# Index scores and key selection moved into the first input projection, page reads to Pool, convolution sums to DVE

**Trace summary.** The page is one execution under the profiler, slowest core; times in us unless marked ns, Lnnn a source line. Parts: engine busy times, 40 slices in busy tenths (PEclk is TensorE's granted clock), DMA queues, the critical chain, the costliest instruction groups (busy, mean ns, idle before and its releaser), DMA issues. The chain is left out here.

```text
span 1819.9 us, 31477 instructions
## 1 busy us (share of the span) xinstructions
PE 1644.9 (90%) x12463; PEld 1517.7 (83%) x12465; DVE 772.4 (42%) x1473; ACT 649.1 (36%) x1282; POOL 296.7 (16%) x362
## 2 busy tenths in 40 slices
PE   7997188989999989989984899998798999998997
PEld 6996056989999989979974677776597999998996
DVE  3413974453333323445426664443445333322335
ACT  3523453242222212245526565554324222222212
POOL 1000721510000002210024333331051000000210
PEclk9999588989999999989996899998898999999998
DMA  5331201223323233213343121001322223223221
GB/s 150 82 91 46 56 1 47 70 61 90 88 84 92 69 102 90 75 35 82 93 119 96 47 62 77 2 1 35 106 70 59 86 87 92 81 81 96 80 79 49
DMA packets 253291, 132.43 MB, mean 73 GB/s; under 512 B 45142, under 2 KB 252106, under 8 KB 253002
## 3 DMA queue, kind: packets, MB, share of 16 engines
q1 hardware_dynamic: 251402, 127.39, 24.6%
q0 software_dynamic: 1792, 3.76, 0.7%
HBM read 124.81 MB, written 10.43 MB: 74 GB/s over the span
## 5 line engine op out<-in xcount | busy, mean ns | idle before, releaser
L227 PE MATMUL ps<-x_hi,w_hi 128*128 128x272 f32 x2224 | 464.0, 290 | 10.2 <-DVE w_lo L242 5.9
L231 PE MATMUL ps<-x_hi,w_lo 128*128 128x272 f32 x2224 | 462.1, 289 | 0.0
L229 PE MATMUL ps<-x_lo,w_hi 128*128 128x272 f32 x2224 | 460.6, 289 | 0.0
L237 ACT ACTIVATE w_hi<-w_raw 128x1024 fp32r<-128x1024 f32 (+1 forms) x179 | 199.6, 1115 | 579.1 <-PE ps L231 573.7
L244 DVE TENSOR_TENSOR w_lo<-w_raw,w_hi 128x1024 fp32r<-128x1024 f32 (+1 forms) x167 | 223.5, 1339 | 393.0 <-ACT w_hi L237 393.0
L227 PEld LDWEIGHTS ps<-x_hi,w_hi 128*128 128x128 f32 x2224 | 351.7, 189 | 12.5 <-DVEq L736 4.8
L229 PEld LDWEIGHTS ps<-x_lo,w_hi 128*128 128x128 f32 x2224 | 351.6, 190 | 0.0
L231 PEld LDWEIGHTS ps<-x_hi,w_lo 128*128 128x128 f32 x2224 | 349.1, 190 | 0.0
L227 PE MATMUL ps<-h_hi,w_hi 128*128 128x272 f32 x704 | 147.9, 292 | 9.6 <-DVEq L952 9.6
L231 PE MATMUL ps<-h_hi,w_lo 128*128 128x272 f32 x704 | 147.1, 291 | 0.0
L229 PE MATMUL ps<-h_lo,w_hi 128*128 128x272 f32 x704 | 146.6, 290 | 0.0
(11 more groups left out here) (451 smaller groups left out, 2357.3 us busy)
## 6 DMA issues: line engine op xcount, KB each, us to landing
w_raw<-in_ffn_w_gate SPq DMA_DIRECT2D x44, 512.0 KB, 3.6
w_raw<-in_ffn_w_up SPq DMA_DIRECT2D x44, 512.0 KB, 3.7
w_raw<-in_ffn_w_down SPq DMA_DIRECT2D x32, 704.0 KB, 4.5
w_raw<-in_ab_w_in SPq DMA_DIRECT2D x17, 512.0 KB, 3.9
w_raw<-in_c_w_in SPq DMA_DIRECT2D x13, 512.0 KB, 3.6
w_raw<-in_c_w_in SPq DMA_DIRECT2D x16, 256.0 KB, 3.3
w_raw<-in_c_w_out SPq DMA_DIRECT2D x32, 128.0 KB, 2.8
w_raw<-in_ab_w_in SPq DMA_DIRECT2D x10, 256.0 KB, 4.9
```

Of the source, the lines that this page charges most:

```text
L227: pe.matmul(out, c.w_hi[:, slot, k, :], x_hi[:, k0 + k, cols], start=first, stop=False)
L229: pe.matmul(out, c.w_hi[:, slot, k, :], x_lo[:, k0 + k, cols], start=False, stop=False)
L231: last = pe.matmul(out, c.w_lo[:, slot, k, :], x_hi[:, k0 + k, cols], start=False, stop=end)
L237: return act.activation(c.w_hi[:, slot, 0:kt, :], c.w_raw[:, slot, 0:kt, :], ACT.Copy, scale=scale)
```

**Starting point.**

| What | us |
|---|---|
| Median of 3 runs | 1823.46 (1821.39 to 1830.19) |
| The profiled execution | 1821.68, span 1819.9 |
| First input projection | 0 to 160.8 of the span |
| Rows stage | 160.8 to 168.7 |
| Preparing stage | 168.7 to 231.9 |
| In it, DVE's selection rounds | 180.5 to 228.0 |
| In it, the last convolution step on Pool | ends 217.1 |
| TensorE busy over the span | 1644.9 (90%) |

**Computes.**

```python
def dsa_block(q, iq, iw, pos, k_all, v_all, ik_all, topk):
    ...
    logits = jnp.einsum('bthd,bsd->bths', iq.astype(F32), ik_all.astype(F32)) * IDX_DIM ** -0.5
    score = jnp.einsum('bths,bth->bts', jax.nn.relu(logits), iw.astype(F32))
    score = jnp.where(causal, score, -jnp.inf)
    top_val, top_idx = lax.top_k(score, topk)
    ...
def ab_mixer(x, start, past, w_in, conv_w, w_out):
    ...
    q, k, v, iq, ik, iw, gate_b, gate_c, h = jnp.split(x @ w_in, AB_SPLITS, axis=-1)
    ...
    iw = iw * IDX_HEADS ** -0.5
    u = gate_c * h
    ...
    full = jnp.concatenate([prev, u], 1)
    conv = full[:, 0:T] * conv_w[0]
    for j in range(1, CONV_W):
        conv = conv + full[:, j:j + T] * conv_w[j]
    b_out = gate_b * conv
    y = jnp.concatenate([a_out, b_out], -1) @ w_out
```

**Change tried.** The projection takes the slabs in another order, the index slabs first, and has three pairs of PSUM banks instead of four. From its slab 5 to 10 each step also has two score products, their relu and their weighting; from slab 11 on, DVE does nine selection steps per slab. Pool issues all page reads there, into the tiles where they stay. In the preparing stage DVE does the convolution's sums and products, ACT one tap of three, and Pool a third of the low stacks instead of two thirds.

```diff
+class Index:
+    FIRST = [4, 5, 9, 7]
+    SCORES, TAKE, STEPS = 5, 11, 9
...
+        self.jobs = [(qb, h) for qb in range(1, NB) for h in range(4)]
...
+    def pe(self, pe, n):
+        c = self.c
+        if n == self.SCORES - 1:
+            pe.wait_ge(self.swapped, 3)
+            for b in range(NB):
+                pe.transpose(c.ps[:, 6, b * P:(b + 1) * P], self.projT[:, 9, b * P:(b + 1) * P], c.k("ident"))
+            pe.transpose(c.ps[0:TS, 7, 0:P], self.projT[:, 9, SEQ:T], c.k("ident")).then_inc(self.iw_turned, 1)
+        for j in self.jobs_at(n):
+            qb, h = self.jobs[j]
+            pe.wait_ge(self.rope_summed, 3)
+            if j < 2:
+                pe.wait_ge(self.iw_set, 1)
+            else:
+                pe.wait_ge(self.relud, j - 1)
+            rows, keys = rows_of(h % 2), (qb + 1) * P
+            pe.matmul(c.ps[:, 6 + j % 2, 0:keys], self.projT[rows, 4 + h // 2, qb * P:(qb + 1) * P],
+                      self.projT[rows, 7, 0:keys], start=True, stop=True).then_inc(self.scored, 1)
...
+    def dve(self, dve, n):
...
+        if n >= self.TAKE:
+            for _ in range(self.STEPS):
+                next(self.taking, None)
...
+    def pool(self, pool):
+        d, table = self.c.dram, self.table
+        pool.wait_ge(self.unit_used, 2)
+        pool.dma_start(table[:, :], d["page_table"].rearrange("(a b) g -> a (b g)", a=1)).then_inc(self.table_in, 16)
...
+                pool.dma_start(self.kikT[:, 0, b, g * PAGE:(g + 1) * PAGE], d["cache_a_k"][0][bass.ds(page, 1)].rearrange("a p g e -> p (a g e)")).then_inc(self.pages_in, 16)
...
 def stage_in_proj ...
+    n_banks = 3 if index else 4
...
                 for n in range(len(slabs)):
                     if 2 <= n + 1 < len(slabs):
                         lo(n + 1)
+                    if index:
+                        index.dve(dve, n)
...
 def stage_prepare ...
+                for k in range(W):
+                    line = acc[:, k % 2, :]
+                    dve.wait_ge(tapped, k + 1)
+                    for j in (1, 2):
+                        linked(dve.scalar_tensor_tensor(line[:, 0:LINE], u[:, k % 2, j:j + LINE], bothT[:, 64 + j * W + k:65 + j * W + k],
+                                                        line[:, 0:LINE], ALU.mult, ALU.add))
+                    dve.tensor_tensor(line[:, 0:SEQ], line[:, 0:SEQ], projT[:, 10 + k, 0:SEQ], ALU.mult)
+                    dve.tensor_tensor(sample(line), sample(line), seq(10 + k), ALU.mult).then_inc(prod, 1)
+                    part = n_lo - n_pool_lo
+                    stacks.fill_lo(dve, stacked, n_pool_lo + k * part // W, n_pool_lo + (k + 1) * part // W)
...
-                    for part in terms:
-                        linked(pool.tensor_tensor(line[:, 0:LINE], line[:, 0:LINE], part, ALU.add))
-                    pool.tensor_tensor(line[:, 0:SEQ], line[:, 0:SEQ], projT[:, 10 + k, 0:SEQ], ALU.mult)
-                    pool.tensor_tensor(sample(line), sample(line), seq(10 + k), ALU.mult).then_inc(prod, 1)
```

More of the change, by code:

```diff
@@ L584, in act, with __init__, begin, jobs_at @@
                 shift(c.xT[:, k, :], k).then_inc(self.done, 1)
-def stage_in_proj(c, name, begin, w, n_q, rope_slabs, plain_slabs, projT):
+class Index:
+    FIRST = [4, 5, 9, 7]
+    SCORES, TAKE, STEPS = 5, 11, 9
+    def __init__(self, c, projT, iw, sel, score, best, table, kikT, v_old):
+        self.c, self.projT, self.iw, self.sel, self.score, self.best = c, projT, iw, sel, score, best
+        self.table, self.kikT, self.v_old = table, kikT, v_old
+        self.jobs = [(qb, h) for qb in range(1, NB) for h in range(4)]
+        first = [sum((q + 1) * P for q in range(1, qb)) for qb in range(1, NB + 1)]
+        self.scores = [score[:, first[i]:first[i + 1]] for i in range(NB - 1)]
+        self.relu = [c.sq_sum[:, 0:SEQ], c.shift[:, 0:SEQ]]
+    def begin(self, sem, swapped, summed, unit_used):
+        self.swapped, self.rope_summed, self.unit_used = swapped, summed, unit_used
+        self.iw_turned, self.iw_set, self.scored, self.relud, self.mixed, self.link, self.table_in, self.pages_in = (sem(s) for s in
+            ("iw_turned", "iw_set", "ix_scored", "ix_relud", "ix_mixed", "ix_link", "pg_table_in", "pages_in"))
+    def jobs_at(self, n):
+        return range(2 * (n - self.SCORES), 2 * (n - self.SCORES) + 2) if 0 <= n - self.SCORES < len(self.jobs) // 2 else []
+    def pe(self, pe, n):
[15 more added lines that the diff above has]
+                      self.projT[rows, 7, 0:keys], start=True, stop=True).then_inc(self.scored, 1)
+    def act(self, act, n):
+        for j in self.jobs_at(n):
+            keys = (self.jobs[j][0] + 1) * P
+            act.wait_ge(self.scored, j + 1)
+            if j >= 2:
+                act.wait_ge(self.mixed, j - 1)
+            act.activation(self.relu[j % 2][:, 0:keys], self.c.ps[:, 6 + j % 2, 0:keys], ACT.Relu, scale=SCALE).then_inc(self.relud, 1)
+    def dve(self, dve, n):
+        c, iw = self.c, self.iw
+        if n == 0:
+            self.linked = Linked(dve, self.link)
+            self.taking = take_best(dve, self.linked, self.scores, [self.best[:, i, :] for i in range(NB - 1)], TOPK_P)
+        if n == self.SCORES - 1:
+            dve.wait_ge(self.iw_turned, 1)
+            dve.tensor_scalar(iw[:, 0:NB, :], c.ps[:, 6, :].rearrange("p (b n) -> p b n", b=NB)[:, :, 0:4], 0.5, None, ALU.mult)
+            dve.tensor_scalar(iw[0:TS, NB, :], c.ps[0:TS, 7, 0:4], 0.5, None, ALU.mult).then_inc(self.iw_set, 1)
+            dve.wait_ge(self.iw_set, 1)
+        for j in self.jobs_at(n):
+            qb, h = self.jobs[j]
+            x, relu = self.scores[qb - 1], self.relu[j % 2][:, 0:(qb + 1) * P]
+            dve.wait_ge(self.relud, j + 1)
+            if h == 0:
+                dve.tensor_scalar(x, relu, iw[:, qb, 0:1], None, ALU.mult).then_inc(self.mixed, 1)
+            else:
+                dve.wait_ge(self.mixed, j)
+                dve.scalar_tensor_tensor(x, relu, iw[:, qb, h:h + 1], x, ALU.mult, ALU.add).then_inc(self.mixed, 1)
+        if n == self.TAKE:
+            dve.wait_ge(self.mixed, len(self.jobs))
+            for qb in range(1, NB):
+                own = self.scores[qb - 1][:, qb * P:(qb + 1) * P]
+                self.linked(dve.scalar_tensor_tensor(own, c.k("causal"), BIG, own, ALU.mult, ALU.add))
+        if n >= self.TAKE:
+            for _ in range(self.STEPS):
+                next(self.taking, None)
+    def dve_end(self, dve):
+        for _ in self.taking:
+            pass
+        for i, x in enumerate(self.scores):
+            dve.tensor_scalar(self.sel[:, i + 1, 0:(i + 2) * P], x, TAKEN, 1.0, ALU.is_equal, ALU.subtract)
+    def pool(self, pool):
+        d, table = self.c.dram, self.table
+        pool.wait_ge(self.unit_used, 2)
+        pool.dma_start(table[:, :], d["page_table"].rearrange("(a b) g -> a (b g)", a=1)).then_inc(self.table_in, 16)
+        pool.wait_ge(self.table_in, 16)
+        for b in range(DEC_B):
+            for g in range(NPAGE):
+                n = b * NPAGE + g
+                page = page_number(pool, table, n, d["cache_a_k"])
+                pool.dma_start(self.kikT[:, 0, b, g * PAGE:(g + 1) * PAGE], d["cache_a_k"][0][bass.ds(page, 1)].rearrange("a p g e -> p (a g e)")).then_inc(self.pages_in, 16)
+                for s in range(2):
+                    pool.dma_start(self.kikT[:, 1, b, g * PAGE + s * HD:g * PAGE + (s + 1) * HD], d["cache_a_ik"][0][bass.ds(page, 1)]
+                                   .rearrange("a p e -> p (a e)")).then_inc(self.pages_in, 16)
+                pool.dma_start(self.v_old[:, b, g, :], d["cache_a_v"][0][bass.ds(page, 1)].rearrange("a p g e -> p (a g e)")).then_inc(self.pages_in, 16)
+        pool.wait_ge(self.pages_in, 16 * 4 * DEC_B * NPAGE)
@@ L591, in stage_in_proj @@
+def stage_in_proj(c, name, begin, w, n_q, rope_slabs, plain_slabs, projT, index=None):
     nc = c.nc
     block, sem = stage(c, name)
-    slabs = rope_slabs + plain_slabs
-    n_rope = len(rope_slabs)
+    place = list(range(len(rope_slabs) + len(plain_slabs)))
+    if index:
+        place = index.FIRST + [k for k in place if k not in index.FIRST]
+    slabs = [(rope_slabs + plain_slabs)[k] for k in place]
+    is_rope = [k < len(rope_slabs) for k in place]
+    ropes = lambda n: sum(is_rope[0:n])
+    scale_of = lambda n: SCALE if place[n] < n_q else 1.0
+    n_banks = 3 if index else 4
@@ L600, in stage_in_proj @@
         start = begin(sem, tmp)
+        if index:
+            index.begin(sem, swapped, summed, unit_used)
         n_dma = [0, 0]
@@ L622, in _ @@
                 start.pool(pool)
+                if index:
+                    index.pool(pool)
             def psum_of(n):
-                return c.ps[:, 2 * (n % 4):2 * (n % 4) + 2, 0:HALF]
+                return c.ps[:, 2 * (n % n_banks):2 * (n % n_banks) + 2, 0:HALF]
             @blk.scalar
@@ L633, in hi @@
                         act.wait_ge(unit_used, n - 1)
```

(112 more changed lines are left out.)

**After the run.** Faster: a run takes 1.3% less time than it did.

The changed kernel takes 1803.25 us (median of 4 runs, 1799.49 to 1807.14) against 1826.83 us of the kernel before beside it. The ratio is 0.987 (95% interval 0.9849 to 0.9892): 1.3% faster, 23.6 us by the medians. The profiled execution took 1799.49 us, its span is 1797.7 us. On the two traces the stage behind preparing begins at 231.90 us before and at 209.02 us after, 22.9 us earlier, and the spans differ by 22.2 us: the rest of the program changes by less than 1 us.

A forecast was written before the change was run, and what follows sets the result against it. TensorE was taken to bound the projection and DVE the preparing stage; 31 us from preparing plus 0.5 from the rows stage minus 5 for score products gives 26.5 us, from 1823.5 to 1797 us, range 1789 to 1808.

The forecast's parts named there:

- The selection is hidden whole: In the projection: nine DVE steps, about 4.45 us, fit each slab's 4.79 us idle; eleven slabs hold all 96 steps.
- The score products cost 5 us: In the projection, where TensorE is full: score products, 6.9 us busy at a lower clock, add about 5 us.
- One slab less to transpose saves 0.5 us: In the rows stage: one transposed slab less saves 0.5 us.
- Preparing saves 31 us: Preparing stage: selection and pages leave, only the convolution remains; about 32 us against 63.2, 31 us less.
- First tap: Convolution in the preparing stage: first tap comes 8 us into the stage, after conv rows land and ACT fills stacks.
- The four rounds: Convolution in preparing: four rounds of about 4.2 us, each ACT tap 0.75, DVE 2.7, ACT rounding 0.75.
- DVE's two sums and two products: Within each convolution round in preparing: two sums and two products on DVE take 2.7 us.
- Pool's last low part: End of preparing, after the convolution's rounds: Pool's last low part takes 1.5 us.
- its four stacks: End of preparing, after the last low part: four of Pool's stacks at 1.27 us each.
- Pool's page reads delay the weights: In the projection: with DVE's tight slabs, page reads delay weight splits; 20 slabs take 7.8 us, not 6.0, costing 36 us; slower 0.03.

**Why the prediction held, and where its sum was off.**

The forecast was 1797 us, within 1789 to 1808, by 26.5 us saved from 1823.5. Measured were 1803.25 us, 23.6 us below the 1826.83 of the kernel before beside it; 22.9 us are saved on the trace. Of the 6 us between forecast and measurement about half (3.4 us) is the base, which came out higher beside the changed kernel, and the rest is the saving.

**Main cause.** The preparing stage fell from 63.2 to 34.7 us, because two chains that stood side by side in it were both shortened: DVE's 96 selection steps went into idle time of DVE in the projection, and the other chain, page reads and convolution, went partly to an earlier stage and partly to the DVE that had come free. The selection's move alone gains nothing. With the selection woven into the projection but pages and convolution left in place, the kernel took 1829.74 us against 1826.88 before: the second chain had ended at 227.3 us, only 4.3 us before DVE's 231.6, and the projection ended 5.4 us later. The ends of the two chains in the kernel before, Pool's and DVE's last stacks, and the first product of the next stage:

```profile
224.82 2.49 POOL L1335 TENSOR_TENSOR w_hi<-a_projT,w_hi 64x512 fp32r<-64x512 f32 x2
230.20 1.39 DVE L1335 TENSOR_TENSOR a_more_stacks<-a_projT,a_more_stacks 64x512 fp32r<-64x512 f32 x2
231.90 0.98 PE L1897 MATMUL ps<-a_iw,tables 32*128 32x4 f32 x4 [17.01 <-PEq L1699]
```

With everything but the convolution's move the stage lasts 49.0 us, with everything but the page reads' move 53.3 us, with all three 34.7 us. The converse, pages and convolution moved with the selection left in the preparing stage, was not run; that it gains little is argued from DVE's chain, which ended that stage. The prediction named DVE alone as the bound there and not the chain 4.3 us behind it; as it priced the three moves together, this did its sum no harm.

**The selection is hidden whole: right.** It was argued that nine steps of 0.495 us fit into 4.79 us of idle time a slab. DVE's idle time fell to 0.2 to 0.4 us a slab, and the slabs still follow at 6.01 us. Left out of the sum was the masking of the scores, 0.93 us more in the first of these slabs; it delayed two low parts, by 0.4 and 0.1 us, and no product of TensorE. With the steps put behind the projection instead, TensorE's slabs took the same 64.5 us and the stage behind preparing began 39.8 us later (1842.53 us in all).

**The score products cost 5 us: right.** They take 5.5 us on TensorE, and the projection ends 5.4 us later. The estimate came from 6.9 us busy in a stretch whose granted clock lay between its two levels (0.81 of full speed on average, between 1.2 and 2.4 GHz); where they stand now, from 57 to 94 us, it is 1.00, the upper one.

**One slab less to transpose saves 0.5 us: wrong.** The step failed because the end of that stage is not TensorE's. Its six stores are issued by SyncE from 163.3 to 166.2 us before and from 168.6 to 171.6 after, and the next stage begins 2.5 and 2.7 us behind the last issue. The slab that is gone was the last to be turned and was not stored, so the stores did not come earlier: the stretch is 7.9 and 8.1 us long.

**Preparing saves 31 us: the mechanism right, one term too small.** First tap: 8 us were estimated, 7.1 measured. The four rounds: 4.2 us each were estimated, 16.8 in all, and it takes 20.5 us from the first tap to the last rounding. Pool's last low part 1.7 us (1.5 estimated), its four stacks 4.9 us (5.1). The mis-sized term is the round, and in it DVE's two sums and two products, 2.7 us: they take 2.5 us in the first round, where Pool is idle, and 4.4, 4.3 and 3.2 us in the other three. Beside Pool one sum took up to 1.80 us instead of 0.80, one product 1.64 instead of 0.69. (The estimated terms add up to 31.4 us, put as about 32; measured are 34.7.) With Pool's work moved in front of and behind the rounds, every sum took 0.80 us and the rounds repeated every 3.94 us.

The trace of before held a sign of this. There, three masking operations of DVE on 128 columns, with two inputs in SBUF, took 1.90 us beside a product of Pool; in the projection, with Pool idle, the same three take 0.93 us:

```profile
178.57 1.90 DVE L1806 SCALAR_TENSOR_TENSOR ix_score<-tables,ix_score 128x128 f32<-128x128 f32 x3
178.60 1.38 POOL L1827 TENSOR_TENSOR cv_u<-a_projT 128x512 f32<-128x512 f32 x1
```

The selection beside Pool's sums showed nothing of it: MAX8, which reads one tile, takes 0.545 us on average before and after.

**Pool's page reads delay the weights: did not happen.** This was the way to a slower kernel. The reads are issued from 37.4 to 81.5 us, and the low parts issued meanwhile still take 1.22 us. TensorE has no wait there that it didn't have before.

**What to carry to other kernels.**

Where two chains share a stage, moving the longer one is worth only the gap between their ends, here 4.3 us of 63; list the ends of all chains before pricing a move, and move them together. Idle time of an engine in a stage that another engine bounds is a place for serial work: cut it into steps that fit one period with its own work, and check the rest (here 0.2 to 0.4 us of 6). Sum DVE's durations for two inputs in SBUF with Pool's work beside them in mind. Pool's work in front of and behind DVE's gave DVE its short durations back here but did not shorten the stage (37.9 us against 34.7), as Pool's own work then stood on the path.

**What the runs showed of the hardware.**

A DVE sum with two inputs in SBUF takes 0.80 us with Pool idle and, when it starts within a Pool instruction that reads SBUF, up to 1.80 us in the same stage. In the second of the convolution's four rounds Pool's 1.26 us product began 0.11 us ahead of DVE's two sums; Pool's kept its 1.26 us, and the sums took 1.0 us more than the 1.64 they take alone. It goes the other way too: Pool's copy of 16 columns, 0.20 us alone, takes 0.59 us when it starts within a sum of DVE. The copy ended at 188.02 us, and the sum it ran into at 187.97; that sum in turn ended 0.61 us behind Pool's product, less than its own 0.80 us. So to within 0.2 us the one that starts second waits for the other to end; they do not share. The Trainium skill, "SBUF — State Buffer", section "Who interferes with whom", says that a DVE instruction with two SBUF inputs contends with a GpSimd (here Pool) instruction that reads SBUF, and its section "Summary: rules for kernel authors" that the second one to issue fully blocks until the first finishes. This trace agrees, by the two ends above.

Issuing page reads on Pool did not suffer from DVE's two-input instructions: 0.53 us each (0.59 at most), beside low parts of 1.22 us.
